# Mixing tail reordered, with the causal mask of the stick-breaking logits added by TensorE

## What was changed

TensorE puts the mask into the logits of each stick-breaking head by two products with the identity before the score products, so VectorE's two maxima per head go, and the mask holds -1e30 instead of 1. The low part of the DSA output and three memsets move behind the work on the GLA scores and states. ScalarE takes the sigmoids ahead of the SiLU, and copies the prompts' stick-breaking outputs before the turned sample weights. TensorE multiplies the prompts' weights by the values before it waits for the sample weights. GpSimd's GLA gating waits for the last stick-breaking weights. The third `w_out` unit is split between the GLA heads, and the turn of the gate stands within the third unit's products.

```diff
-            keep_where(causal[:], [[-1, P]], 0, 1, ALU.is_gt, 1.0)
+            keep_where(causal[:], [[-1, P]], 0, 1, ALU.is_gt, LOGIT_OFF)
...
                     if h == 0:
                         pool.wait_ge(silu_r_ready.sem, silu_r_ready.at(l, 1))
+                        pool.wait_ge(weights_ready.sem, weights_ready.at(l, 10))
...
-                act.wait_ge(u_odd.sem, u_odd.at(l, NU // 2))
-                act.activation(U[:, RB:RB + 4, :], U[:, RB:RB + 4, :], ACT.Silu).then_inc(silu_r_ready.sem, 1)
                 for h in range(HA):
                     act.wait_ge(z_mm.sem, z_mm.at(l, 5 + h + 1))
                     act.activation(keep[:, h, :], ps[:, 4 + h, 0:N], ACT.Sigmoid, scale=-QSCALE).then_inc(keep_ready.sem, 1)
+                act.wait_ge(u_odd.sem, u_odd.at(l, NU // 2))
+                act.activation(U[:, RB:RB + 4, :], U[:, RB:RB + 4, :], ACT.Silu).then_inc(silu_r_ready.sem, 1)
...
+                mix_prompts(0)
+                mix_prompts(1)
                 act.wait_ge(wt_tr.sem, wt_tr.at(l, 5))
                 act.activation(sb_swT[:], ps[:, 2, :].rearrange("p (i r) -> p i r", r=P), ACT.Copy)
                 new_weights(3, wt_ready)
-                mix_prompts(0)
-                mix_prompts(1)
...
                     act.activation(act_hi[:, 2 + h, :], gla_out[:, h, :], ACT.Copy).then_inc(gla_hi.sem, 1)
-
-                for u in range(U_WOUT + 2, U_F2IN):
-                    split_hi(u, u % 2)
+                    if h == 1:
+                        split_hi(U_WOUT + 2, (U_WOUT + 2) % 2)
+
+                split_hi(U_WOUT + 3, (U_WOUT + 3) % 2)
...
-                dve.wait_ge(dsa_hi.sem, dsa_hi.at(l, 1))
-                dve.tensor_tensor(act_lo[:, 6:8, :], dsa_out[:], act_hi[:, 6:8, :].bitcast(F32), ALU.subtract).then_inc(dsa_lo.sem, 1)
-                dve.memset(rest[:, :, P:P + 1], 1.0)
-                dve.memset(rest[:, :, N + 1:N + 2], 1.0)
-                dve.memset(rest_s[:, :, NK:NK + 1], 1.0)
...
+                dve.memset(rest[:, :, P:P + 1], 1.0)
+                dve.memset(rest[:, :, N + 1:N + 2], 1.0)
+                dve.memset(rest_s[:, :, NK:NK + 1], 1.0)
                 for h in range(HA):
                     dve.wait_ge(keep_ready.sem, keep_ready.at(l, h + 1))
-                    for a in (0, 2 * P):
-                        dve.tensor_tensor(keep[:, h, a:a + P], keep[:, h, a:a + P], causal[:], ALU.max)
-                    dve.drain()
...
+                dve.wait_ge(dsa_hi.sem, dsa_hi.at(l, 1))
+                dve.tensor_tensor(act_lo[:, 6:8, :], dsa_out[:], act_hi[:, 6:8, :].bitcast(F32), ALU.subtract).then_inc(dsa_lo.sem, 1)
                 mix_low_prompts(0)
                 mix_low_prompts(1)
                 invert_gla_std(0)
...
                     if h >= 2:
                         invert_gla_std(h)
+                    if h == 2:
+                        split_lo(U_WOUT + 2, (U_WOUT + 2) % 2)
...
                 dve.wait_ge(states_stored.sem, states_stored.at(l, 4))
-                split_lo(U_WOUT + 2, (U_WOUT + 2) % 2)
                 spread_gate(1)
...
                     products(0, 0)
                     products(0, 1)
+                    if turn_gates is not None:
+                        turn_gates()
                     ready(1)
...
+                    if masked:
+                        for a in (0, 2 * P):
+                            pe.matmul(ps[:, bank, a:a + P], ident[:], causal[:], start=(a == 0), stop=False, skip_group_check=True)
+                        pe.matmul(ps[:, bank, 0:P], U[rows, q_tile + c, 0:P], key(c)[rows, 0:P], start=False, stop=True, skip_group_check=True)
+                        pe.matmul(ps[:, bank, P:N], U[rows, q_tile + c, P:NP], key(c)[rows, 0:NP], start=False, stop=True,
+                                  skip_group_check=True).then_inc(done.sem, 1)
+                        return
...
+                pe.wait_ge(wt_ready.sem, wt_ready.at(l, 4))
+                for c in range(2):
+                    prompt_values(sb_wT, SB_PV_BANK, c, lambda t, h: TM[:, t, TM_VA + 64 * h:TM_VA + 64 * h + 64])
                 pe.wait_ge(weights_ready.sem, weights_ready.at(l, 10))
-                pe.wait_ge(wt_ready.sem, wt_ready.at(l, 2))
                 for i in range(PAIRS):
                     pe.transpose(ps[:, 2, i * P:(i + 1) * P], keep_s[:, i, 0:PAST], ident[:])
                 turn_new_weights(keep_s, 3, wt_tr)
-                pe.wait_ge(wt_ready.sem, wt_ready.at(l, 4))
-                for c in range(2):
-                    prompt_values(sb_wT, SB_PV_BANK, c, lambda t, h: TM[:, t, TM_VA + 64 * h:TM_VA + 64 * h + 64])
...
-                gates_to_tokens(1, 1)
-                last_two(U_WOUT + 2, WOUT_CHUNKS[2:4], act_hi, act_lo, 1, gla_ready)
+                last_two(U_WOUT + 2, WOUT_CHUNKS[2:4], act_hi, act_lo, 1, gla_ready, lambda: gates_to_tokens(1, 1))
```

More of the change, by code:

```diff
@@ L1852, in gates_to_tokens, with last_two @@
                     m.then_inc(gate_tr.sem, 1)
-                def last_two(u, chunks, src_hi, src_lo, nth, ready):
+                def last_two(u, chunks, src_hi, src_lo, nth, ready, turn_gates=None):
                     def products(n, k):
@@ L1983, in turn_sb_keys, with scores_prompt @@
                     m.then_inc(kt_tr.sem, 1)
-                def scores_prompt(h, bank, q_tile, key, done):
+                def scores_prompt(h, bank, q_tile, key, done, masked=False):
                     rows = slice(64 * (h % 2), 64 * (h % 2) + 64)
                     c = h // 2
+                    if masked:
[5 more added lines that the diff above has]
+                        return
                     pe.matmul(ps[:, bank, 0:P], U[rows, q_tile + c, 0:P], key(c)[rows, 0:P], start=True, stop=True)
@@ L2168, in _ @@
                         pe.wait_ge(att_ready.sem, att_ready.at(l, h // 2 + 1))
-                    scores_prompt(h, 4 + h, QA, lambda c: U[:, KA + c, :], z_mm)
+                    scores_prompt(h, 4 + h, QA, lambda c: U[:, KA + c, :], z_mm, True)
                 def turn_weights(h):
```

## What the kernel has to compute

```python
def stick_breaking_block(q, qpos, k, v, kpos):               # A: 4 heads of 64
    z = einsum('bqhd,blhd->bhql', q, k) * (DH_A ** -0.5)
    mask = kpos[None, :] < qpos[:, None]
    log_keep = where(mask, log_sigmoid(-z), 0.0)             # keep = 1 where masked
    cum = cumsum(log_keep, axis=-1)
    w = where(mask, exp(log_sigmoid(z) + cum[..., -1:] - cum), 0.0)
    return einsum('bhql,blhd->bqhd', w, v)

# in token_mixing: B is gated linear attention (GLA), 4 heads of 128 values, C is DSA
o_b, s_new = gla_recurrence(q * DK_B ** -0.5, k, v, log_a, gla_state, GLA_BLOCK)
o_b = rms_norm(o_b, g_gla) * silu(rb)
o = concatenate([o_a, o_b, o_c], axis=-1)
return o @ w_out
```

## Baseline

| what | before |
|---|---|
| median of 3 runs | 1674.54 us (1673.45 to 1676.48) |
| profiled execution | 1675.07 us, span 1673.5 us |
| mean granted clock of TensorE | 0.983 |
| TensorE busy | 1600.8 us, 96% of the span |
| VectorE busy | 818.6 us, 49% |
| ScalarE busy | 577.3 us, 34% |
| GpSimd busy | 152.1 us, 9% |
| chain that ended last | PE 85%, DVE 7%, ACT 2%, DVEq 2% |

### Profiler output for the unedited kernel

One profiled execution on the slowest core, in us unless ns is written; L12 is line 12 of the kernel. 1 busy time (PEld: TensorE's weight loads), 2 busy tenths in 40 slices (PEclk: granted clock), 3 DMA queues, 4 the chain that ended last, 5 costly groups with the idle time before them and its releaser, 6 DMA issues.

```text
span 1673.5 us, 25807 instructions
## 1 busy us (share of the span) xinstructions
PE 1600.8 (96%) x10150; PEld 1458.1 (87%) x10150; DVE 818.6 (49%) x1147; ACT 577.3 (34%) x779; POOL 152.1 (9%) x227
## 2 busy tenths in 40 slices
PE   4999999999988899999999999999999898999998
PEld 3999998779987799998879999987999778999986
DVE  3434442458567644443364444335674775444424
ACT  3322222363553522222252222225535534222222
POOL 5000000010341000000010000000105210000000
PEclk8999999999998999999999999999999899999999
DMA  9677744643344467443557744355534162444432
GB/s 350 183 241 222 229 130 159 211 139 103 100 131 168 134 203 250 126 125 127 183 186 230 232 126 125 126 182 171 164 101 144 38 227 76 125 125 125 133 128 79
DMA packets 252695, 266.01 MB, mean 159 GB/s; under 512 B 11680, under 2 KB 216606, under 8 KB 252611
## 3 DMA queue, kind: packets, MB, share of 16 engines
q1 hardware_dynamic: 230512, 183.52, 36.5%
q0 software_dynamic: 22080, 81.26, 14.0%
q10 hardware_dynamic: 18, 0.04, 0.0%
HBM read 258.70 MB, written 6.09 MB: 158 GB/s over the span
## 4 chain that ended last, share of the span: by engine, by line
PE 85%; DVE 7%; ACT 2%; DVEq 2%; DMA 1%; SPq 1%; issue 1%; ACTq 0%
PE ps L1789 19%; PE ps L1791 19%; PE ps L1790 19%; PE ps L1834 7%; PE ps L1836 7%; PE ps L1838 7%; PE ps L1752 2%; DVE x L1270 1%; DMA w_ada_g<-in_w_ada_dram 1%; DVE w_lo L1231 1%; PE ps L2101 1%; ACT square_out L828 1%; SPq L508 1%; PE ps L1851 1%; DVE gstate_new L1653 1%
## 5 line engine op out<-in xcount | busy, mean ns | idle before, releaser
L1789 PE MATMUL ps<-act_hi,w_hi 128*128 128x384 f32 x1696 | 572.5, 338 | 0.0
L1791 PE MATMUL ps<-act_hi,w_lo 128*128 128x384 f32 x1696 | 567.1, 334 | 0.0
L1790 PE MATMUL ps<-act_lo,w_hi 128*128 128x384 f32 x1696 | 566.8, 334 | 0.0
L1231 DVE TENSOR_TENSOR w_lo<-w_raw,w_hi 128x2048 fp32r<-128x2048 f32 x158 | 363.7, 2302 | 237.4 <-ACT w_hi L873 206.5
L1789 PEld LDWEIGHTS ps<-act_hi,w_hi 128*128 128x128 f32 x1696 | 318.4, 188 | 10.3 <-issue 9.9
L873 ACT ACTIVATE w_hi<-w_raw 128x2048 fp32r<-128x2048 f32 x128 | 245.4, 1917 | 226.8 <-PE ps L1838 226.6
L1790 PEld LDWEIGHTS ps<-act_lo,w_hi 128*128 128x128 f32 x1696 | 318.5, 188 | 0.0
L1791 PEld LDWEIGHTS ps<-act_hi,w_lo 128*128 128x128 f32 x1696 | 318.4, 188 | 0.0
L1307 DVE TENSOR_TENSOR hid_f<-silu_g,ps 128x384 f32<-128x384 f32 x88 | 48.8, 554 | 383.8 <-ACT silu_g L926 383.8
L926 ACT ACTIVATE silu_g<-ps 128x384 f32<-128x384 f32 x88 | 43.3, 492 | 555.2 <-PE ps L1791 555.2
L1834 PE MATMUL ps<-w_hi,hid_hi 128*128 128x512 f32 x528 | 164.3, 392 | 0.0
(11 more groups left out here) (385 smaller groups left out, 1460.9 us busy)
## 6 DMA issues: line engine op xcount, KB each, us to landing
w_raw<-in_w_ffn_in_dram SPq DMA_DIRECT2D x176, 512.0 KB, 5.1
w_ada_sb<-in_w_ada_dram POOLq DMA_DIRECT2D x45, 1024.0 KB, 7.0
w_raw<-in_w_ffn_out_dram SPq DMA_DIRECT2D x88, 512.0 KB, 4.1
w_raw<-in_w_in_dram SPq DMA_DIRECT2D x46, 512.0 KB, 4.6
w_ada_g<-in_w_ada_dram POOLq DMA_DIRECT2D x16, 1024.0 KB, 5.5
w_raw<-in_w_out_dram SPq DMA_DIRECT2D x16, 512.0 KB, 5.9
w_ada_g<-in_w_ada_dram SPq DMA_DIRECT2D x5, 1024.0 KB, 11.9
w_ada_s<-in_w_ada_dram POOLq DMA_DIRECT2D x3, 1024.0 KB, 9.5
```

Of the source, the lines that this page charges most:

```text
L1231: dve.tensor_tensor(w_lo[slot][:], w_raw[slot][:], w_hi[slot][:].bitcast(F32), ALU.subtract).then_inc(lo_ready.sem, 1)
L1789: pe.matmul(out, w, a, start=first, stop=False)
L1790: pe.matmul(out, w, al, start=False, stop=False)
L1791: return pe.matmul(out, wl, a, start=False, stop=last)
```

## Forecast, written ahead of the run

TensorE was taken to bound the kernel, losing time in the tail only where it waits. Waits of 10.1 + 11.4 us less 2 x 3.2 us added gave 15.1 us saved: 1659.5 us, range 1653 to 1667.

## Timing with the edit

New time over old: 0.9978, so close to no change.

The changed kernel takes 1671.55 us (median of 20 runs, 1665.97 to 1674.99) where the kernel before takes 1674.75 us (20 runs, 1672.19 to 1676.48). The ratio is 0.9978, 95% interval 0.997 to 0.9986: faster by 3.2 us, where 15.1 us were forecast.

The account below looks back on a forecast made before the run.

Parts of the forecast that it names:

- the wait for the gate: TensorE's wait for the gate in the mixing tail: two tiles of products cover it, so 3.2 and 3.6 us go.
- The mask products: Eight products of 128 columns a layer on TensorE, ahead of the sigmoids, adding about 2.2 us.
- The waits for the scores and for the sample weights: TensorE's waits: most of 1.2 us a layer for scores goes; those of 4.0 and 4.9 us for sample weights are filled.
- the wait for the sigmoids: TensorE's wait of 1.7 us in each layer, attacked because the sigmoids no longer queue behind the SiLU and its table.
- new waits: Allowance of 1 us a layer for the prompt values waiting for ScalarE's copies of the turned weights.
- The way to the other side: ScalarE's table changes delay its later copies while masks cost 2.2 us; old waits return, about 1679 us; chance of slower 0.02.

## Afterwards

### Why the prediction was wrong

The forecast was 1659.5 us, 15.1 us faster; measured were 1671.55 against 1674.75 us. The direction was right and the size was not. Of the missing 11.9 us, 9.4 are missing where the wait for the gate was to go, 1.7 in the stretch before it, and 0.8 is the difference between the tails of the two traces and the two medians.

**The main cause: the wait for the gate came back in another place.** The prediction reckoned that two tiles of products would cover the turn of the gate, so that its waits of 3.2 and 3.6 us would go. They went, and with them nothing was gained: from the first `w_out` product to the next FFN's first product, called the second part below, the two layers took 53.28 + 53.18 = 106.5 us before and 56.14 + 52.89 = 109.0 us after, a loss of 2.6 us where 6.8 us of gain had been put down.

The step that failed is this cover: VectorE's order was followed for the third `w_out` unit's split, but not for what it does after the gate. VectorE reads the turned gate before it splits the fourth `w_out` unit. With the turn moved behind two tiles, VectorE stood idle for 4.0 us ahead of that read, and TensorE then waited 3.8 us in each layer for the split. And behind this lay a second limit: VectorE and ScalarE split the next FFN's first unit before they renormalise the output, and its transfer took 14.4 us in the later layer. In the trace of the kernel before this can already be seen, here in the earlier layer (start, us):

```profile
547.84 2.29 DVE L1236 TENSOR_TENSOR first_lo<-w_raw,first_hi 128x2048 fp32r<-128x2048 f32 x1 [2.38 <-ACT first_hi L866]
550.74 0.69 DVE L1263 TENSOR_TENSOR gate_tok<-ps,gate_tok 128x512 f32<-128x512 f32 x1 [0.61 <-PE ps L1838]
```

That split ends 0.6 us before VectorE reads the output, and in the later layer 0.1 us before it (1366.81 + 2.29 against 1369.23). So there were 0.6 and 0.1 us of slack, where the sum needed 3.6 and 3.2.

That this is the cause was shown by moving the two splits. With the fourth unit's split ahead of the gate the ratio to the kernel before stayed at 0.9978; with the first unit's split moved alone it was 1.0001; with both moved it was 0.9919 (1662.33 us), and the second part took 49.71 us in each layer, 3.5 us less than before the change. That is about what the prediction had booked for the gate, though not by its sum: TensorE's wait for the gate is gone there, and a wait of 3.0 us stands for the second renormalised tile, 0.7 us before.

Most of the loss beyond zero goes with TensorE's clock, for which the prediction had no term. The later layer's second part became 0.3 us shorter, the earlier layer's 2.9 us longer, and there the granted clock was 0.50 from about 513.7 to 520.5 us. With the mask alone put back on VectorE, which changes nothing in the order of this part, the earlier layer's took 53.86 us with a clock of 1.00 in its first 6 us. By that the low clock cost about 2.3 us (an estimate from these two traces).

**The mask products: right for themselves, too low as a whole.** The prediction priced eight mask products at 2.2 us a layer from other full-row products. The masks of two heads, issued together, took 1.09 us, so 2.2 us a layer, as reckoned, with some luck: the four products of 384 columns that it was priced from took 3.24 us at a mean clock of 0.86, and 2.68 us (505.83 to 508.51) at 1.00 in the changed kernel, by which the sum would have been 1.8 us. What was not priced is their place. The score products of two heads use opposite halves of the rows and took 0.75 us a pair when they followed each other; with mask products between them the same two took 1.70 us, and 0.86 us once the masks were taken out from between. The Trainium skill, in "TensorE: Matmul & The Clock Gate", Part 3: Packing small matmuls, has it that products which use different tiles of the array can run in it at the same time; by that rule, neighbours on opposite halves share their time, and the pair's 0.75 against 1.70 us agrees. In all the mask on TensorE lengthened the stretch from the first GLA score product to the first `w_out` product by 3.7 us a layer (35.05 us, and 31.35 us with the mask put back on VectorE), of which 1.7 us went when the masks of two heads were issued ahead of the pair. With the mask put back on VectorE alone the kernel took 1660.92 us, ratio 0.9913: the mask as made here is a loss, and the rest of the reordering is what gained. That this time is near the forecast is chance, as the gain booked for the gate is missing there too (53.86 and 54.25 us for the second part).

**The stretch before the first `w_out` product: nearly right, in part by luck.** The waits for the scores and for the sample weights went, 6.1 us in the earlier layer and 5.2 us in the later, and the wait for the sigmoids fell from 1.7 to 0.6 us. The prediction's sum for this stretch, net of 2.2 us of masks and 1 us of new waits, was 4.6 us in the earlier and 3.7 us in the later layer; measured were 38.68 - 35.05 = 3.6 us and 37.98 - 35.04 = 2.9 us. Two terms were too low: the masks, as told, and the new waits, which were 0.9 us for ScalarE's copies of the turned weights, and 1.2 to 1.6 us for the low part of the samples' outputs, which VectorE makes behind two reciprocals of 2.55 us each. A gain that was not booked made up for much of that: in the kernel before, the prompt values behind the 4.9 us wait took 3.24 us (505.69 to 508.93) at a granted clock of 0.50, and in the changed kernel the same products took 1.73 us (503.16 to 504.89) at 1.00.

**The way to the other side did not happen.** The prediction's case for a slower kernel was that ScalarE, which now changes its table from sigmoid to SiLU and back, would hold up its later copies. The table loads took 1.28 us each, and ScalarE was not late by them: after the last of them it still waited 3.77 us for the sample logits that the table was for.

### What to carry to other kernels

When work is moved later on one engine, list what each other engine has queued behind the result, in its own order: what stands behind the read but does not need it is delayed with it, and has to be moved too. A wait that looks covered may have a second limit with a few tenths of a microsecond of slack under it; the trace before shows that as the short idle time ahead of the next engine's instruction, and here, as long as either limit stayed, removing the other gave nothing. Keep products that use opposite halves of the rows next to each other, and put full-row products before or after the pair.

### What else the runs showed

The same stretch did not always run at the same clock. In the changed kernel TensorE began the first `w_out` unit after 1.24 us of idle time in the earlier layer and after 1.57 us in the later one. The windows around the two starts (window, us, busy time of PE, PEld, DVE, ACT and POOL, granted clock, DMA share, GB/s):

```profile
515.00:521.00 6.00, 5.26 (x13) 4.17 (x14) 5.95 (x19) 0.00 (x0) 0.55 (x1) 0.54 0.00 0
...
1334.00:1340.00 6.00, 5.31 (x23) 4.43 (x24) 5.95 (x19) 0.00 (x0) 0.59 (x1) 1.00 0.01 3
```

A clock of 0.54 means that most of the stretch ran at the lower of the two levels, 1.2 GHz of 2.4: 13 records of products in 6 us, where the later layer has 23. The idle time was not what brought it: the clock fell at about 513.7 us, while TensorE was still at the 32-row products of the states ahead of that wait, which took 1.53 us here and 1.21 us in the later layer. Before them it had issued products of 32 columns for 3.6 us, without a break, in both layers. What decides between the layers these runs do not show. The 20 runs of the changed kernel, from 1665.97 us at a mean clock of 0.990 to 1674.99 us at 0.982, spread over 9 us; those of the kernel before over 4.3 us. In the run with all three edits (mask on VectorE, both splits moved) the same stretch had a clock of 0.60 in the later layer and of 1.00 in the earlier, and the part from the first `w_out` product to the next FFN took 51.51 us in the one and 49.71 us in the other.

VectorE gained where GpSimd's products were moved out of its way. The four scans of the sample weights took 3.03 us before, while GpSimd multiplied the GLA outputs (from 1317.59 us), and 1.64 us after, when GpSimd starts behind the last weights (at 1320.61 us); the difference that follows them fell from 1.39 to 0.82 us. The Trainium skill, in "SBUF — State Buffer", Terms, tells of a port pair that VectorE and GpSimd hold in turn, for a whole instruction each; the scans' times agree with that, though no run here moved GpSimd's products alone.
